# Expert down units lowered by VectorE, output tiles taken in couples, and a first square kept in PSUM, in a two-block transformer kernel

## The chip, the cores and the metric

The kernel runs on one core of one Trainium2 chip. The metric is the device time of one execution in microseconds (us); less is better. Five engines work beside each other and meet only at semaphores: TensorE (PE) multiplies, VectorE (DVE), ScalarE (ACT) and GpSimd (POOL) work on elements, and SyncE (SP) starts the transfers of weights. Matrix results lie in PSUM banks, everything else on the chip in SBUF.

## The reference, cut to what matters

Two blocks of two layers each work on 256 tokens of width 1024, one behind the other. The first block has modulated feed-forward layers around a short convolution and an attention; the second has in each layer a mixer, a cross-attention to a memory of 256 rows, and a feed-forward layer that is made of 16384 experts of one neuron each. Its last part is what the change touches most:

```python
def second_block(x, mem, ...):
    for l in range(DEPTH):
        x = x + head_group_mixer(rmsnorm(x, mix_norm[l]), w_in[l], ...)
        x = x + memory_cross_attn(rmsnorm(x, xa_norm[l]), rmsnorm(mem, mem_norm[l]), xa_wq[l], ...)
        x = x + peer_ffn(rmsnorm(x, peer_norm[l]), peer_wq[l], peer_keys[l], peer_u[l], peer_v[l])
    return rmsnorm(x, final_norm)

def peer_ffn(h, w_pq, sub_keys, expert_u, expert_v):
    q = (h @ w_pq).reshape(B, S, PEER_HEADS, 2, PEER_DQ // 2)
    ...                                    # the 16 best of 128 x 128 experts for each head
    def retrieve(args):
        hc, ic, gc = args
        u = jnp.take(expert_u, ic, axis=0)
        a = jnp.einsum('cd,chkd->chk', hc, u)
        w = gc * jax.nn.gelu(a, approximate=False)
        return jnp.einsum('chk,chkd->cd', w, jnp.take(expert_v, ic, axis=0))
```

`rmsnorm(x, g)` divides by the root of the mean of the squares of a token's 1024 values, so every norm needs a sum of squares over the whole residual.

## The kernel before

**Units.** All weights come as a stream of units, 128 x 1024 floats (512 KB), through four slots of the tile `raw`. A float32 product is made as three products of two rounded parts, `high` and `low`, of either side (lines 606 to 608: high times low, high times high, low times high), so each unit is split: ACT copies `raw` to the rounded `high` (line 1277) once the slot is free, then DVE (line 1765) or POOL (line 567) makes `low = raw - high`, and PE's `take()` waits for `low_ready`. Which engine lowers which units is a fixed split by count. In each layer of the second block the stream has 88 units of the routing part (`UNITS_ROUTED`), 128 of the experts' up stage and 128 of their down stage. DVE lowers the first four while the part before ends; POOL lowers the next 216 (`UNITS_POOL`), which reach to the fourth unit of the down stage; DVE lowers the rest.

**Experts.** All 128 x 128 experts are computed densely. The up stage (128 units) writes its activations to DRAM (`acts_spill`). The down stage (128 units, called d0 to d127 here) reads them back in pairs, one pair for two units, into `acts_in` (two buffers, 256 KB a transfer). DVE's `weigh(m, j)` (line 2452 twice, line 1765 once) multiplies the activations of one unit by `weight_of` and splits the product into `weighed_hi` and `weighed_lo`, which PE multiplies with the unit, 24 matmuls of 512 columns. There are two buffers of weighed values.

**The order around the change.** It is written out by hand, in loops on each engine's queue, and held together by counts. DVE's down loop does, in iteration n: wait until PE has used d(n), `weigh` unit n+2, lower one unit. SP's loop is

```python
                    sp.wait_ge(S["low_ready"], unit.value(1 - SLOTS))
...
                    for n in range(4):
                        issue(io["experts"][i * 4 + (layer * 256 + (NK + 8 + n))])
                        if n % 2:
...
                            acts_load(i * 2 + (3 + n // 2), 1 - n // 2)
```

where the first line is in `issue`: unit n of the stream is asked for only when unit n-4 has been lowered, since it takes that unit's slot. So SP's queue reads: raw d(8), raw d(9), acts pair 3, raw d(10), raw d(11), acts pair 4, and so on (pair p belongs to units 2p and 2p+1).

**Residuals.** `add_last` (line 1812 for the sum, line 1842 for `h_lo`) adds the last eight output tiles to the residual, tile by tile; ACT squares each tile, and DVE's `gather` (line 1758) sums the squares. The first projection behind a residual starts with `ready(k)`, which waits at each of its eight k-steps for the tile k of the new residual.

Of the kernel before, what the change touches and what calls it, by code (L numbers as in the profile page):

```python
# [20 lines left out]
P = 128  # L21
# [40 lines left out]
PAIRS = NK // 2  # L62


UNITS_POOL = UNITS_ROUTED + NK


FILL_SQUARES, FILL_INVERSE = {512: (5, 7), 256: (2, 7)}, (3, 7)
# [74 lines left out]
def two_blocks(nc, io):  # L143
# [6 lines left out]
    with ctx:  # L150
# [408 lines left out]
        @block.gpsimd  # L559
        def _(pool):  # L560
            T = tallies()
            all_t = list(T.values())

            def low_part(slot):
                col = slice(slot * UNIT, (slot + 1) * UNIT)
                pool.wait_ge(S["high_ready"], T["high_ready"].next())
                pool.tensor_tensor(low[:, col], raw[:, col], high[:, col].bitcast(f32), ALU.subtract)\  # L567
                    .then_inc(S["low_ready"], 1)

            def low_parts(units):  # L570
                with repeat(pool, units // SLOTS, all_t, {"high_ready": SLOTS}):
                    for slot in range(SLOTS):
                        low_part(slot)

            T["high_ready"].n = UNITS_1 + SLOTS
            T["head_ready"].n = 5
            for layer in range(LAYERS):

                pool.wait_ge(S["low_ready"], T["high_ready"].value())
                for slot in range(SLOTS):  # L580
                    low_part(slot)
                low_parts(UNITS_H - SLOTS)

                pool.wait_ge(S["head_ready"], T["head_ready"].next(4))
                for slot in range(SLOTS):
                    low_part(slot)
                low_parts(UNITS_POOL - UNITS_H - SLOTS)

                T["high_ready"].next(UNITS_2 - UNITS_POOL)


        @block.tensor
        def _(pe):
# [168 lines left out]
            def out_tiles(rhs, n, ready=None, gained=False):  # L762

                for o in range(KD):
# [3 lines left out]
                        pe.wait_ge(S["split"], T["split"].value(o - 1))  # L768
                    project(ps[4 + o % 2][:, 0:n], rhs, ready=None if o else ready)

            def to_sbuf(n, rhs, t, fresh=False, rows=0, between=None, ready=None):


                if T["evacuated"].n:
                    pe.wait_ge(S["evacuated"], T["evacuated"].value(-rows))
                first = T["evacuated"].n
                if fresh:
                    project_first([ps[u][:, 0:t] for u in range(4)], [rhs] * 4)
                for u in range(4 * fresh, n):
                    if u >= 4:  # L780
                        pe.wait_ge(S["evacuated"], T["evacuated"].at(first + u - 3))
                    project(ps[u % 4][:, 0:t], rhs, ready=None if u else ready)
                    if between:
                        between(u, first)
                T["evacuated"].next(n)
# [206 lines left out]
            for layer in range(LAYERS):  # L992
# [166 lines left out]
                for u in range(4):  # L1159
                    for c in query_tiles(u):  # L1160
                        if c == 15:
                            wait("tile_low", KD)
                        if c >= 4:
                            pe.wait_ge(S["split"], T["split"].at(split + c - 3))
                        project(ps[c % 4][:, 0:TOK], scaled_x, ready=None if c else tile_scaled)
                    if u == 0:
                        norm_sums(squares2, whole, alone=False)
                    pe.wait_ge(S["split"], T["split"].at(split + 4 * u + 4))
# [93 lines left out]
        def _(act):  # L1262
# [22 lines left out]
            T["gelu_done"].n = 2  # L1285
            T["spread"].n = 2

            def square(x, sq, k, cols):
                act.activation(sq[:, k, cols], x[:, k, cols], ACT.Square).then_inc(S["squared"], 1)

            def squares(x, sq, cols):
                for k in range(KD):
                    square(x, sq, k, cols)

            def residual_squares(x, sq, cols, units, table=True, gained=None):

# [3 lines left out]
                for o in range(KD):  # L1300
# [4 lines left out]
                    if gained:  # L1305
                        hi, gain_at = gained
                        act.activation(hi[:, o, :], x[:, o, :], ACT.Copy, scale=gain_at(o))                            .then_inc(S["normed"], 1)
                    square(x, sq, o, cols)
                    used(first)

            def roots(cols):
# [167 lines left out]
            for layer in range(LAYERS):  # L1479
# [4 lines left out]
                act.dma_start(tables_m, io["tables_m"]).then_inc(S["mix_loaded"], 16)  # L1484
                used(6)
                wait("mem_loaded", 16)
                squares(mem_raw, mem_squares, whole)
                used(4)
                roots(whole)
                used(8)  # L1490
# [217 lines left out]
        def _(dve):  # L1708
# [42 lines left out]
            def gather(sq, k, cols, part=None):  # L1751
# [2 lines left out]
                wait("squared")  # L1754
                if 1 <= k < KD - 1:
                    settle()
                    old, new = [sq[:, 0, cols] if part is None or k == end else part for end in (1, KD - 2)]
                    mark(dve.tensor_tensor(new, old, sq[:, k, cols], ALU.add))
                if k == KD - 2:
                    settle()  # L1760
# [84 lines left out]
            def add_last(layer, sub, cols, streams, units, x=x1, sq=squares1, gained=None, then=None):  # L1845


                for o in range(KD):
                    if then and o == KD - 1:
                        make_gain(*then)  # L1850
                    wait("unit_used", units)
                    add_tile(o % 2, o, layer, sub, streams, x)
                    if gained:

                        dve.wait_ge(S["residual_added"], T["residual_added"].value(o + 3))
                        lower_gained(o, x[:, o, :], gained, vecs2[:, o:o + 1])
                    low_parts(units - (then is not None and o == KD - 1))
                    gather(sq, o, cols if x is x1 else slice(0, TOK))

            def late_begin(slot):  # L1860
# [276 lines left out]
            for layer in range(LAYERS):  # L2137
# [321 lines left out]
                weigh(1, 1)  # L2459
                dve.wait_ge(S["low_ready"], T["high_ready"].value())  # L2460
                hold()
                with repeat(dve, NK // 4 - 1, all_t, {"unit_used": 4, "dve_step": 8, "high_ready": 4,
                                                      "acts_back0": 16, "acts_back1": 16}) as i:
                    for m in range(4):
                        wait("unit_used")
                        weigh(m + 2, i * 4 + (m + 2))
                        low_parts(1)
                for m in range(2):
                    wait("unit_used")
                    weigh(m + 2, NK - 2 + m)  # L2470
# [216 lines left out]
```

## Time and profile before

| | us |
|---|---|
| median of 3 runs | 3621.69 |
| lowest and highest of them | 3616.22 and 3624.16 |
| the profiled execution | 3620.47 |
| its span in the profile | 3618.7 |

The profiled execution is the one that the trace shows. Its span runs from the first instruction to the last; 1.8 us of the execution's time lie outside it. The profile counts 65624 instructions and a mean granted TensorE clock of 0.996 of full speed. Busy shares of an engine are over the whole span, in which stages with different limits follow each other.

### The profile page before, as it was taken

The page shows a single profiled execution, that of the slowest core. Times are in us where ns is not written, and L with a number is a line of the kernel's source. Part 1 is how long each engine was busy: PE and PEld are TensorE (multiplying, and loading weights), DVE is VectorE, ACT ScalarE, POOL GpSimd, SP SyncE. Part 2 cuts the span into 40 slices and gives each one's busy share as a digit, 9 for nine tenths or more (in the row PEclk, how much of TensorE's full clock was granted, in tenths as well). Part 3 has the DMA queues.
Part 4 walks back from the last instruction along what each step waited for, and adds up shares of the span by engine and source line. Part 5 has one row for each costly group of instructions (what it writes and reads, how often), then busy time and mean ns, then how long its engine had stood idle before and what let it go on. Part 6 is the DMA issues. An engine that isn't in the chain of part 4 may idle for free.

```text
span 3618.7 us, 65624 instructions
## 1 busy us (share of the span) xinstructions
PE 3559.0 (98%) x22742; PEld 3266.2 (90%) x22742; DVE 2606.5 (72%) x4691; ACT 1585.3 (44%) x2204; POOL 1028.0 (28%) x436
## 2 busy tenths in 40 slices
PE   9999999999999999999999999999999999999999
PEld 7888888888888879998999999888889999998887
DVE  7868787777874566645479676888743697668887
ACT  3223323223322355456555555444465555554443
POOL 0000000000000000045688777000267687881000
PEclk9999999999999999999999999999999999999999
DMA  7555544554543324663467666777745476667776
GB/s 254 187 168 164 168 134 146 168 186 146 174 157 101 104 71 145 197 215 117 148 188 234 222 220 227 247 249 254 244 148 159 146 240 215 220 226 240 253 252 211
DMA packets 203269, 682.64 MB, mean 189 GB/s; under 512 B 22497, under 2 KB 24673, under 8 KB 193889
## 3 DMA queue, kind: packets, MB, share of 16 engines
q1 hardware_dynamic: 174162, 570.31, 48.9%
q10 hardware_dynamic: 28944, 110.11, 8.7%
q8 instruction: 107, 1.75, 0.2%
q14 instruction: 56, 0.46, 0.0%
HBM read 643.63 MB, written 36.70 MB: 188 GB/s over the span
## 4 chain that ended last, share of the span: by engine, by line
PE 83%; DVE 9%; issue 2%; POOL 2%; DMA 2%; ACT 1%; SPq 0%; DVEq 0%; POOLq 0%; ACTq 0%
PE bank L606 25%; PE bank L607 25%; PE bank L608 25%; POOL low L567 2%; PE bank L1193 2%; DVE low L1765 1%; PE bank L820 1%; DVE best_p L2320 1%; DVE top_i L2320 1%; DMA acts_in<-acts_spill 1%; PE bank L798 1%; DVE best L2316 1%; DVE sums L2385 0%; DVE sums L2388 0%; DVE choice L2391 0%
## 5 line engine op out<-in xcount | busy, mean ns | idle before, releaser
L567 POOL TENSOR_TENSOR low<-raw,high 128x1024 fp32r<-128x1024 f32 x432 | 1027.8, 2385 | 2246.4 <-DVE low L1765 1920.2
L1277 ACT ACTIVATE high<-raw 128x1024 fp32r<-128x1024 f32 x1040 | 1092.0, 1056 | 1230.0 <-PE bank L608 870.7
L606 PE MATMUL bank<-h_lo,high 128*128 128x256 f32 (+1 forms) x4080 | 1250.2, 306 | 9.3 <-DVE h_lo L1842 3.2
L607 PE MATMUL bank<-h_hi,high 128*128 128x256 f32 (+1 forms) x4080 | 1246.0, 305 | 0.0
L608 PE MATMUL bank<-h_hi,low 128*128 128x256 f32 (+1 forms) x4080 | 1246.0, 305 | 0.0
L606 PEld LDWEIGHTS bank<-h_lo,high 128*128 128x128 f32 x4080 | 779.7, 191 | 45.0 <-issue 5.3
L607 PEld LDWEIGHTS bank<-h_hi,high 128*128 128x128 f32 x4080 | 779.7, 191 | 32.7 <-issue 0.7
L608 PEld LDWEIGHTS bank<-h_hi,low 128*128 128x128 f32 x4080 | 779.8, 191 | 32.1
L1765 DVE TENSOR_TENSOR low<-raw,high 128x1024 fp32r<-128x1024 f32 x612 | 732.3, 1218 | 30.8 <-ACT high L1277 29.5
L606 PE MATMUL bank<-low,weighed_hi 128*128 128x512 f32 x1024 | 390.5, 381 | 6.2 <-DVE weighed_lo L1765 6.2
L607 PE MATMUL bank<-high,weighed_hi 128*128 128x512 f32 x1024 | 389.5, 380 | 0.0
L608 PE MATMUL bank<-high,weighed_lo 128*128 128x512 f32 x1024 | 389.2, 380 | 0.0
L1868 DVE CUSTOM_DVE_ANT_0 late_junk<-late_raw,cond_rows 128x1024 f32<-128x1024 f32 x256 | 313.1, 1223 | 6.5
L606 PE MATMUL bank<-up_lo,high 128*128 128x512 f32 (+1 forms) x768 | 273.2, 356 | 3.2 <-DVE low L1765 1.7
L607 PE MATMUL bank<-up_hi,high 128*128 128x512 f32 (+1 forms) x768 | 272.8, 355 | 0.0
L608 PE MATMUL bank<-up_hi,low 128*128 128x512 f32 (+1 forms) x768 | 272.8, 355 | 0.0
L1611 ACT ACTIVATE acts_out<-bank 128x256 f32<-128x256 f32 x256 | 98.4, 384 | 329.5 <-PE bank L608 329.4
L606 PEld LDWEIGHTS bank<-low,weighed_hi 128*128 128x128 f32 x1024 | 194.1, 190 | 36.8 <-DVE weighed_lo L1765 4.9
L608 PEld LDWEIGHTS bank<-high,weighed_lo 128*128 128x128 f32 x1024 | 194.4, 190 | 27.9
L607 PEld LDWEIGHTS bank<-high,weighed_hi 128*128 128x128 f32 x1024 | 194.4, 190 | 27.3
L2432 DVE TENSOR_TENSOR weight_of<-bank,weight_of 128x512 f32 x128 | 88.4, 691 | 152.5 <-ACT weight_of L1645 151.5
L1812 DVE SCALAR_TENSOR_TENSOR x<-bank,mod,x 128x256 f32<-128x256 f32 (+1 forms) x136 | 60.6, 480 | 166.0 <-PE bank L608 164.7
(337 smaller groups left out, 4607.8 us busy)
## 6 DMA issues: line engine op xcount, KB each, us to landing
raw<-in_experts SPq DMA_DIRECT2D x512, 512.0 KB, 3.4
raw<-in_w SPq DMA_DIRECT2D x176, 512.0 KB, 4.2
late_raw<-in_mod_late ACTq DMA_DIRECT2D x64, 1024.0 KB, 4.9
acts_spill<-acts_out ACTq DMA_DIRECT2D x128, 256.0 KB, 2.3
acts_in<-acts_spill SPq DMA_DIRECT2D x128, 256.0 KB, 3.6
raw<-in_w_in SPq DMA_DIRECT2D x56, 512.0 KB, 4.2
raw<-in_w SPq DMA_DIRECT2D x64, 384.0 KB, 3.2
raw<-in_w SPq DMA_DIRECT2D x64, 320.0 KB, 3.6
```

The costliest lines, as they stand in the source:

```text
L567: pool.tensor_tensor(low[:, col], raw[:, col], high[:, col].bitcast(f32), ALU.subtract)\
L606: pe.matmul(out, a[0], b[1], start=start, stop=False, **more)
L607: pe.matmul(out, a[0], b[0], start=False, stop=False, **more)
L608: return pe.matmul(out, a[1], b[0], start=False, stop=stop, **more)
L1193: mm = pe.matmul(out, hot_rows[:, 1 + g % 2, q, :], hot_gated[:, g % 2, q].rearrange("p a n -> p n a"), start=True, stop=True)
L1277: act.activation(high[:, slot * UNIT:(slot + 1) * UNIT], raw[:, slot * UNIT:(slot + 1) * UNIT], ACT.Copy)\
L1611: act.activation(by_halves(acts_out[:, j % 4, :]), unpaired(ps[j % 2][:, 0:TOK]), ACT.Gelu)\
L1765: return dve.tensor_tensor(lo, whole, hi.bitcast(f32), ALU.subtract)
L1812: ins = dve.scalar_tensor_tensor(out=out, in0=bank, scalar=mod[:, bass.ds(j * 2 + col, 1)], in1=old, op0=ALU.mult, op1=ALU.add)
L1868: dve.tensor_tensor_reduce(out=late_junk, in0=late_raw[:, (2 * slot + u) * UNIT:(2 * slot + u + 1) * UNIT], in1=cond_rows[:, stream, :], s ...
L2320: mark(dve.max_index(where(g)[:, lo], values(g)[:, lo], src(g)))
L2432: dve.tensor_tensor(out, sums[:, 1], out, ALU.add).then_inc(S["spread_copied"], 1)
```

## The change

There are four edits.

- `UNITS_POOL` falls by three: POOL no longer lowers d1, d2 and d3 of each layer's down units, only d0. DVE lowers d1 and d2 ahead of its down loop, then one unit an iteration as before, which is now d(n+3) where it was d(n+4), and one more behind the loop.
- `project_couple` takes the first two output tiles behind a residual together, at six places (three in each layer of the second block: `w_in`, `xa_q`, `peer_q`): k-steps 0 to 6 of tile 0, 0 to 6 of tile 1, then step 7 of tile 0 and step 7 of tile 1.
- The square of the first residual tile goes to a PSUM bank in place of SBUF, where the sums are `squares2`, and likewise for the memory's squares; the first addition in `gather` then reads one operand from PSUM and one from SBUF.
- In `add_last` with `gained` (the last feed-forward layer of the first block) DVE lowers its two weight units ahead of `h_lo` for the first seven tiles; before, it lowered them behind it.

```diff
-UNITS_POOL = UNITS_ROUTED + NK
+UNITS_POOL = UNITS_ROUTED + NK - (SLOTS - 1)
...
-                low_parts(UNITS_POOL - UNITS_H - SLOTS)
+                low_parts(UNITS_POOL - 1 - UNITS_H - SLOTS)
+                low_part(0)
...
+            def project_couple(outs, rhs, ready):
+
+                w = [take() for _ in outs]
+
+                def tiles(n, ks):
+                    for k in ks:
+                        if n == 0:
+                            ready(k)
+                        mm = paired3(outs[n], [part[:, k * P:(k + 1) * P] for part in w[n]], rhs(k), k == 0, k == KD - 1)
+                    return mm
+
+                for n in range(len(outs)):
+                    tiles(n, range(KD - 1))
+                for n in range(len(outs)):
+                    tiles(n, (KD - 1,)).then_inc(unit_used, 1)
...
+                if ready:
+                    project_couple([ps[u][:, 0:t] for u in range(2)], rhs, ready)
                 for u in range(4 * fresh, n):
...
-                    project(ps[u % 4][:, 0:t], rhs, ready=None if u else ready)
+                    if not ready or u >= 2:
+                        project(ps[u % 4][:, 0:t], rhs)
...
-                        project(ps[c % 4][:, 0:TOK], scaled_x, ready=None if c else tile_scaled)
+                        if c == 0:
+                            project_couple([ps[n][:, 0:TOK] for n in range(2)], scaled_x, tile_scaled)
+                        elif c > 1:
+                            project(ps[c % 4][:, 0:TOK], scaled_x)
...
-            def square(x, sq, k, cols):
-                act.activation(sq[:, k, cols], x[:, k, cols], ACT.Square).then_inc(S["squared"], 1)
...
+            def square(x, sq, k, cols, first=None):
+                out = first if first is not None and k == 0 else sq[:, k, cols]
+                act.activation(out, x[:, k, cols], ACT.Square).then_inc(S["squared"], 1)
...
-                    square(x, sq, o, cols)
+                    square(x, sq, o, cols, ps[7][:, TOK:2 * TOK] if sq is squares2 else None)
...
-                squares(mem_raw, mem_squares, whole)
+                squares(mem_raw, mem_squares, whole, ps[7][:, TOK:2 * TOK])
...
+                    if gained and o < KD - 1:
+                        low_parts(units)
                     if gained:
...
-                    low_parts(units - (then is not None and o == KD - 1))
+                    if not gained or o == KD - 1:
+                        low_parts(units - (then is not None and o == KD - 1))
...
                 dve.wait_ge(S["low_ready"], T["high_ready"].value())
                 hold()
+                low_parts(SLOTS - 2)
                 with repeat(dve, NK // 4 - 1, all_t, {"unit_used": 4, "dve_step": 8, "high_ready": 4,
                                                       "acts_back0": 16, "acts_back1": 16}) as i:
                     for m in range(4):
                         wait("unit_used")
                         weigh(m + 2, i * 4 + (m + 2))
                         low_parts(1)
+                low_parts(1)
```

DVE's queue at the start of the down stage reads as follows before: the second `weigh` ahead of the loop, the wait for POOL's last `low`, and the loop's first iteration, with lines of the kernel before.

```order
L2452 TENSOR_TENSOR weighed_hi<-acts_in,weight_of 128x256
L2452 TENSOR_TENSOR weighed<-acts_in,weight_of 128x256
L1765 TENSOR_TENSOR weighed_lo<-weighed,weighed_hi 128x256 [waits dve_step]
L1725 MEMSET idle 128x1 [waits low_ready]
L129 UNCONDITIONAL_BRANCH
L129 ISA
L1713 ISA [waits unit_used]
L2452 ISA [waits acts_back1]
L2452 TENSOR_TENSOR weighed_hi<-acts_in,weight_of 128x256
L2452 TENSOR_TENSOR weighed<-acts_in,weight_of 128x256
L1765 TENSOR_TENSOR weighed_lo<-weighed,weighed_hi 128x256 [waits dve_step]
L1765 TENSOR_TENSOR low<-raw,high 128x1024 [waits high_ready]
```

The same place in the changed kernel, with its own line numbers (2480 is `weigh`, 1790 is `lower`):

```order
L2480 TENSOR_TENSOR weighed<-acts_in,weight_of 128x256
L1790 TENSOR_TENSOR weighed_lo<-weighed,weighed_hi 128x256 [waits dve_step]
L1749 MEMSET idle 128x1 [waits low_ready]
L1790 TENSOR_TENSOR low<-raw,high 128x1024 [waits high_ready] x2
L129 UNCONDITIONAL_BRANCH
L129 ISA
L1737 ISA [waits unit_used]
L2480 ISA [waits acts_back1]
L2480 TENSOR_TENSOR weighed_hi<-acts_in,weight_of 128x256
L2480 TENSOR_TENSOR weighed<-acts_in,weight_of 128x256
L1790 TENSOR_TENSOR weighed_lo<-weighed,weighed_hi 128x256 [waits dve_step]
L1790 TENSOR_TENSOR low<-raw,high 128x1024 [waits high_ready]
```

Two `low` of DVE have come in ahead of the loop; the loop's rows are the same, but its first `low` is now that of d3 and was that of d4.

SP's loop, the half that ends in an odd pair, has the same rows before and after; a transfer of `raw` waits for `low_ready`, and the transfer of `acts_in` stands behind both of them in the queue.

```order
L454 ISA [waits low_ready]
L454 DMA raw<-in_experts 128x1024
L454 ISA [waits low_ready]
L454 DMA raw<-in_experts 128x1024
L529 ISA [waits spilled1]
L529 DMA acts_in<-acts_spill 128x512
```

Nothing moved on SP; what moved is the place on DVE at which the awaited `low` is made.

In `add_last` with `gained`, DVE's rows for one output tile are before (x_77 is the new residual `x2`, x_52 the old one `x1`, squares_79 the sums of squares):

```order
L1812 SCALAR_TENSOR_TENSOR x_77<-bank,mod,x_52 128x256 [waits unit_used]
L1842 SCALAR_TENSOR_TENSOR h_lo<-x_77,vecs,h_hi 128x256 [waits normed,residual_added]
L1765 TENSOR_TENSOR low<-raw,high 128x1024 [waits high_ready] x2
L1758 TENSOR_TENSOR squares_79<-squares_79 128x256 [waits dve_step,squared]
L1812 SCALAR_TENSOR_TENSOR x_77<-bank,mod,x_52 128x256 [waits unit_used]
```

and in the changed kernel:

```order
L1837 SCALAR_TENSOR_TENSOR x_77<-bank,mod,x_52 128x256 [waits unit_used]
L1790 TENSOR_TENSOR low<-raw,high 128x1024 [waits high_ready] x2
L1867 SCALAR_TENSOR_TENSOR h_lo<-x_77,vecs,h_hi 128x256 [waits normed,residual_added]
L1783 TENSOR_TENSOR squares_79<-squares_79 128x256 [waits dve_step,squared]
L1837 SCALAR_TENSOR_TENSOR x_77<-bank,mod,x_52 128x256 [waits unit_used]
```

The two `low` have moved ahead of `h_lo`, which waits for ACT.

## Rows read from the trace of the kernel before

**Rows 1.** The page: span, and the first row of its busy times.

```profile
span 3618.7 us, 65624 instructions
PE 3559.0 (98%) x22742; PEld 3266.2 (90%) x22742; DVE 2606.5 (72%) x4691; ACT 1585.3 (44%) x2204; POOL 1028.0 (28%) x436
```

**Rows 2.** VectorE's rows from 2251: start us, us, engine, line, operation, tiles.

```profile
2251.42 2.60 DVE L2452 TENSOR_TENSOR weighed_hi<-acts_in,weight_of 128x256 fp32r<-128x256 f32 x1
2253.94 2.58 DVE L2452 TENSOR_TENSOR weighed<-acts_in,weight_of 128x256 f32<-128x256 f32 x1
...
2256.97 0.42 DVE L2452 TENSOR_TENSOR weighed_hi<-acts_in,weight_of 128x256 fp32r<-128x256 f32 x1
```

**Rows 3.** GpSimd's row at the same time; in brackets the idle time before it.

```profile
2251.18 5.05 POOL L567 TENSOR_TENSOR low<-raw,high 128x1024 fp32r<-128x1024 f32 x2 [0.75 <-ACT high L1277]
```

**Rows 4.** TensorE's rows at the same time.

```profile
2257.02 0.48 PE L606 MATMUL bank<-low,weighed_hi 128*128 128x512 f32 x1 [2.02 <-DVE weighed_lo L1765]
...
2259.30 0.63 PE L608 MATMUL bank<-high,weighed_lo 128*128 128x512 f32 x1
```

**Rows 5.** Windows: us, busy by engine, then granted clock, DMA share, GB/s.

```profile
2258.40:2261.80 3.40, 3.40 (x9) 2.69 (x8) 1.35 (x3) 0.55 (x1) 0.00 (x0) 0.50 0.73 263
...
2264.00:2577.00 313.00, 312.32 (x1445) 272.26 (x1444) 277.31 (x480) 128.65 (x122) 0.00 (x0) 1.00 0.76 253
...
3577.00:3580.00 3.00, 3.00 (x15) 2.62 (x15) 2.97 (x6) 0.40 (x1) 0.00 (x0) 1.00 0.45 128
```

**Rows 6.** VectorE's rows in the down loop, from 2262.

```profile
2262.51 1.22 DVE L1765 TENSOR_TENSOR low<-raw,high 128x1024 fp32r<-128x1024 f32 x1
2264.40 0.42 DVE L2452 TENSOR_TENSOR weighed_hi<-acts_in,weight_of 128x256 fp32r<-128x256 f32 x1 [0.67 <-PE bank L608]
...
2265.54 1.22 DVE L1765 TENSOR_TENSOR low<-raw,high 128x1024 fp32r<-128x1024 f32 x1
...
2269.60 0.42 DVE L2452 TENSOR_TENSOR weighed_hi<-acts_in,weight_of 128x256 fp32r<-128x256 f32 x1 [0.34 <-PE bank L608]
```

**Rows 7.** SyncE's transfer of activations in that stretch (time of the issue).

```profile
2264.55 0.33 SPq L529 DMA_DIRECT2D acts_in<-acts_spill  x1
```

**Rows 8.** The tile `acts_in`: waits for its transfers (us, times), time to landing.

```profile
  DMA acts_in<-acts_spill: 11.2, 11
DMA to landing us min/median/max: 2.7/3.6/7.1
```

**Rows 9.** The chain that ended last, 2370 to 2380: start us, us, what.

```profile
2371.73 1.23 DVE low L1765
...
2373.64 5.45 DMA acts_in<-acts_spill
...
2379.23 0.10 DVE weighed_hi L2452
```

**Rows 10.** VectorE near the end of the first layer's down loop.

```profile
2577.55 0.43 DVE L2452 TENSOR_TENSOR weighed_hi<-acts_in,weight_of 128x256 fp32r<-128x256 f32 x1 [0.68 <-DMA acts_in<-acts_spill]
```

**Rows 11.** TensorE's waits from 1500 to 1600: us in total, times, longest.

```profile
PE bank L606 <- DVE low L1765: 1.7, 4, 1.1
PE bank L606 <- issue: 1.3, 1, 1.3
PE bank L606 <- DVE h_lo L1842: 0.6, 1, 0.6
```

**Rows 12.** TensorE's waits for GpSimd's `low` in the whole span.

```profile
PE bank L606 <- POOL low L567: 2.1, 2, 1.0
```

**Rows 13.** Line 1758, `gather`: duration in ns (least, median, most), first and last start.

```profile
L1758 DVE TENSOR_TENSOR bank<-bank,h x16: 420/422/424, 1744.3 to 2838.9; 128x256 f32<-128x256 f32 x16
...
L1758 DVE TENSOR_TENSOR bank<-h x4: 1872/1875/1879, 1740.6 to 2827.6; 128x256 f32<-128x256 f32 x4
```

**Rows 14.** TensorE's waits from 1740 to 1750.

```profile
PE bank L606 <- issue: 0.5, 1, 0.5
```

**Rows 15.** TensorE's waits for `weighed_lo` from 3570 to 3582.

```profile
PE bank L606 <- DVE weighed_lo L1765: 1.5, 1, 1.5
```

More of the change, by code:

```diff
@@ L1286, in _, with squares @@
             T["spread"].n = 2
-            def square(x, sq, k, cols):
-                act.activation(sq[:, k, cols], x[:, k, cols], ACT.Square).then_inc(S["squared"], 1)
-            def squares(x, sq, cols):
+            def square(x, sq, k, cols, first=None):
+                out = first if first is not None and k == 0 else sq[:, k, cols]
+                act.activation(out, x[:, k, cols], ACT.Square).then_inc(S["squared"], 1)
+            def squares(x, sq, cols, first=None):
                 for k in range(KD):
-                    square(x, sq, k, cols)
+                    square(x, sq, k, cols, first)
             def residual_squares(x, sq, cols, units, table=True, gained=None):
@@ L1756, in gather @@
                     settle()
-                    old, new = [sq[:, 0, cols] if part is None or k == end else part for end in (1, KD - 2)]
+                    old = sq[:, 0, cols] if part is None else part
+                    new = sq[:, 0, cols] if part is None or k == KD - 2 else part
                     mark(dve.tensor_tensor(new, old, sq[:, k, cols], ALU.add))
```

## The prediction

> **What bounds the kernel now.** I began with the page. PE is busy for 3559.0 of 3618.7 us [rows 1], so the time is PE's work plus some 60 us in which it stands still, and an edit gains only where it removes one of those stops. It loses wherever it makes PE wait. I therefore listed PE's stops by what ended them, and read the rows around each place that an edit touches.
>
> The largest stop that the edits touch is at the start of each layer's down stage. PE stands still for 2.02 us at 2257.02 because `weighed_lo` of d1 is late [rows 4]. VectorE's rows say why: the two multiplications of that `weigh` took 2.60 and 2.58 us, where the same instruction takes 0.42 a moment later [rows 2]. They ran while POOL lowered two units from 2251.18 to 2256.23 [rows 3]. Then a second price follows. For 3.4 us the granted clock was 0.50 [rows 5], that is 1.2 GHz and not 2.4, and a matmul took 0.63 us [rows 4]. At half speed 3.4 us of work is 1.7 us late.
>
> The down loop behind it is where most of the changed instructions lie: 313 us in layer 0, with PE busy for 312.32 of them at a granted clock of 1.00 [rows 5]. PE is the limit there, but the transfers of activations are not far from it: of 128, eleven made VectorE wait, for 11.2 us in all [rows 8].
>
> **The down stage after the change: what it gains.** POOL no longer works beside VectorE while d1 is weighed. The second `weigh` should then take what a `weigh` takes in the loop, 1.14 us from its start to the start of the `low` behind it (2264.40 to 2265.54) [rows 6]. VectorE now has two `low` of 1.22 us each [rows 6] to do ahead of the loop. So the loop's first `weigh` starts at 2251.42 + 1.14 + 2 x 1.22 = 2255.0, and not at 2256.97 [rows 2], 1.9 us earlier. Layer 1 runs the same code, so I count twice that, -3.8 us. PE's stop and the slow clock behind it should go as well. They only give that gain if the loop then follows PE's pace; they are kept for a rival.
>
> **The down stage: what it loses.** This is the large term, and it is not in any instruction that is added or taken away. The loop's rows are the same before and after, but the `low` in iteration n is d(n+3) now and was d(n+4). Follow one pair of activations with that. SP asks for pair k+1 only behind raw d(2k+5) in its queue, and raw d(2k+5) waits until d(2k+1) has been lowered. Units 2k+2 and 2k+3 need that pair, and `weigh(2k+2)` is the first to.
>
> Before, d(2k+1) is lowered behind `weigh(2k-1)`. The rows show it for k = 2: the `low` at 2262.51 is d5, SP asks for pair 3 at 2264.55 [rows 7], and `weigh(6)` starts at 2269.60 [rows 6], 5.05 us later. After, d(2k+1) is lowered behind `weigh(2k)`. For k = 2 that is the `low` at 2265.54 [rows 6]. And `weigh(2k)` had itself to wait for pair k. So each pair of activations is asked for only after the pair before it has arrived and been used, and the steps from one to the next stand in a ring, which nothing shortens:
>
> - from the start of `weigh(2k)` to the start of the `low` behind it 1.14 us (2264.40 to 2265.54) [rows 6];
> - the `low` 1.22 us [rows 6];
> - from its end to the issue of the pair, with the raw unit's issue ahead of it on SP: 2262.51 + 1.22 = 2263.73 to 2264.55 is 0.82 us [rows 6, 7], and 2371.73 + 1.23 = 2372.96 to 2373.64 is 0.68 [rows 9]; I take 0.75;
> - from issue to landing 3.6 us, the median of 128 [rows 8];
> - from landing to the start of the next `weigh` 2373.64 + 5.45 = 2379.09 to 2379.23, 0.14 us [rows 9].
>
> The ring takes 1.14 + 1.22 + 0.75 + 3.6 + 0.14 = 6.85 us for two units. Today `weigh(2)` starts at 2256.97 [rows 2] and `weigh(124)` at 2577.55 [rows 10], 61 pairs in 320.58 us, 5.255 us a pair, which is PE's pace. The difference of 1.595 us, 61 times in each of two layers, is +194.6 us. Behind the last of these, pair 63 waits for a count of weighed units alone, so it is outside the ring.
>
> The uncertain step is the landing. It is 2.7 us at the least and 7.1 at the most [rows 8], and 5.45 in one case of the chain [rows 9]. Each 0.1 us is worth 12.2 us. The starved loop moves the same bytes in 6.85 us and not in 5.255, so the 16 transfer engines, 0.76 busy now [rows 5], would be busy for 0.58, which speaks for a landing somewhat below the median; the long ones pull a mean above it, and here every one counts. I take 3.6 itself, and 3.1 and 4.0 as the likely ends for a mean: -61 and +49 us.
>
> **The other edits.** In the stretch from 1500 to 1600 PE stops for 1.7 us at `low` of VectorE, 1.3 at "issue" and 0.6 at `h_lo` [rows 11]. This is the residual that ends block 1 and the first projection of block 2. VectorE there stands at `h_lo`, which waits for ACT, with the next two weight units unlowered behind it. With the `low` ahead, the wait for ACT is covered by 2.4 us of own work, and the couple puts seven k-steps of tile 1 ahead of the one k-step that needs the last residual tile. I take all of it: -3.6 us; the low bound of the gain is 0, if VectorE is simply late.
>
> At the other five couples PE shows no stop that the couple could fill, so I cost them at nothing. What hides the price is the lead of POOL: the first unit's slot is released 21 matmuls later, and POOL lowers its successor later. PE waited for POOL's `low` twice in the whole span, 1.0 us at most [rows 12]. Were that lead gone, five such waits would cost +5 us.
>
> The first addition of `gather` takes 1.875 us four times, where one with a PSUM operand takes 0.42 [rows 13]. At the first of them PE stops for 0.5 us [rows 14], since its last transposed tile comes late; four such stops are -2.0 us. Nothing that follows takes that place, because ACT's write to PSUM replaces one to SBUF. The memory's squares are summed far from PE's path, so there I count 0.
>
> **Sum.** The profiled execution took 3620.5 us, 1.2 below the median: 3620.5 + 194.6 - 3.8 - 3.6 - 2.0 = 3805.7. With 1.2 for the median that is 3806.9; I give **3806**.
>
> **The rivals.** *The ring does not close, and only the gains remain (other side).* It would need a landing of 5.255 - 3.25 = 2.0 us or less, or an order on SP that is not the one I read. Then the gains are 3.6 and 2.0 as above, and 2.0 + 1.7 in each layer for PE's stop and the half clock: 3621.7 - 13.0 = **3609**. Against it: of 128 landings none took less than 2.7 us [rows 8], and SP's rows put the pair behind the raw unit. Chance 5 in 100.
>
> *The landing is short.* A loop with gaps leaves the queue empty, and every pair could land as the fastest did, in 2.7 us [rows 8]. The ring is then 5.95 us and the time 3806 - 122 x 0.9 = **3696**. Against it: each pair is still asked for right behind 512 KB of weights, and only the fastest of 128 took 2.7. Chance 7 in 100. The Trainium skill has a formula that would go further ("DMA: Bandwidth & Descriptors", "Anatomy of one DMA"): some 2.0 us and a size-dependent part, bytes over 436e3 for each us. Worked out as an estimate for 256 KB it is 2.6 us, and the total by it would be 3684 us; the page fits it to transfers that GpSimd issues, and this trace's median of 3.6 for SyncE's does not agree.
>
> *The clock falls.* The starved loop makes PE stop once in a pair, for about 6.85 - 5.2 = 1.6 us. Behind a stop of 2.02 us the granted clock was 0.50 [rows 4, 5], but at the end of the second layer's loop, behind one of 1.5 us at the same instruction [rows 15], it stayed 1.00 [rows 5]; 1.6 lies nearer to the latter. A single 3.4 us at half clock costs 1.7 us, about what PE stands still in a pair anyway, so it could be hidden. If half the pairs ran wholly at 1.2 GHz, where the 48 matmuls would take twice PE's 5.2 us, 10.4, the extra is 61 x 3.55 = 217 us: **4023**. Chance 6 in 100. The Trainium skill describes this course ("TensorE: Matmul & The Clock Gate", "HAM oscillation"): waits for transfers between short runs of matmuls throttle the clock again and again.
>
> *No change beyond the noise.* The landing would have to be 2.1 us in the mean; chance 1 in 100.
>
> **How the numbers follow.** The forecast of a closed ring with a median landing holds 81 in 100, and its range by the landing is 3806 - 61 = 3745 to 3806 + 54 = 3860, the upper end with the 5 us of the couples. The other cases have 19 in 100 and stay outside, so this is the range. This kernel's measurement tells about 0.2% (7 us) from no change. Slower are the forecast, the short landing and the fallen clock, 94 in 100; faster is the open ring, 5; the same 1.
>
> **What would show it.** In the changed profile: starts of every second `weighed_hi` 6.85 us apart; VectorE waiting for the transfers of `acts_in` about 120 times for some 240 us, where it is 11 times and 11.2 us; PE waiting for `weighed_lo` about 120 times for some 190 us; the time in the two down loops only, and all other stages as now or shorter. POOL would have 426 `low` and VectorE 618 on that line, with no `weigh` of 2.6 us left and no stop and half clock at the stage's start; no addition of 1.875 us on bank tiles; PE's waits between 1500 and 1600 below 1 us. I am wrong if `weigh` keeps 5.25 us a pair, or if SP asks for a pair ahead of the `low` that I put in front of it.

## The result, and the profile after

The changed kernel took 3800.34 us (median of 6 runs, 3790.07 to 3802.86). The kernel before took 3622.93 in 6 runs beside it (3614.43 to 3625.55). The ratio is 1.0489, with a 95% interval from 1.0471 to 1.0507: the change makes the kernel 4.9% slower, by some 177 us.

The page of the profile after, first the span and the busy times, which answer to [rows 1]:

```profile
span 3798.0 us, 65550 instructions
PE 3589.2 (95%) x22742; PEld 3259.8 (86%) x22742; DVE 2587.0 (68%) x4697; ACT 1583.0 (42%) x2204; POOL 1010.9 (27%) x430
```

PE has the same 22742 matmuls but its share falls from 98% to 95%. VectorE has six instructions more and GpSimd six fewer; the only busy time that grows is PE's, by 30 us, without added work: the view lets the last matmul ahead of a stop run on to its modelled end, 0.16 us longer than in a row of matmuls, and the first one behind a stop takes 0.1 us longer, some 120 times. So the time went into waiting. The list of waits of all engines says whose (engine, line, what it waited for, us in total, times, longest):

```profile
DVE weighed_hi L2480 <- DMA acts_in<-acts_spill: 200.9, 93, 6.3
...
PE bank L607 <- DVE weighed_lo L1790: 159.3, 119, 5.4
...
DVE weighed_hi L2480 <- PE bank L609: 69.8, 33, 2.7
```

VectorE's waits for the pairs of activations have risen from 11 to 93 [rows 8]. Of the 33 that the view puts down to PE, 29 are the same waits: `weigh` waits for PE and for the pair, and the view names one of them. In the trace, each of the 61 pairs in each layer (pairs 2 to 62) is weighed 0.14 us behind its landing, with nothing in between; before, 1.15 and 1.21 us lay between them in the median of the two layers. PE then waits for `weighed_lo` once in a pair, 1.34 us in the mean.

The chain that ended last, from 2400 on (start us, us, what), shows the ring; it answers to [rows 9]:

```profile
2399.87 1.23 DVE low L1790
...
2401.26 0.33 SPq L454
...
2401.78 3.77 DMA acts_in<-acts_spill
...
2405.70 0.10 DVE weighed_hi L2480
...
2406.86 1.21 DVE low L1790
...
2408.87 3.35 DMA acts_in<-acts_spill
...
2412.36 0.11 DVE weighed_hi L2480
```

No PE appears in it. Over the whole loop PE has 11% of this chain in the first layer and 17% in the second, where it had 89% in the first before; the chain comes to PE now where the view books the wait for a pair on PE. Each transfer begins some 0.75 us after a `low`, and that `low` 1.14 us after a `weigh` which began when the transfer before had landed. From one `weigh` to the next it is 2412.36 - 2405.70 = 6.66 us here.

VectorE's rows of `weigh(2)` and `weigh(124)` in the two layers (start us, us):

```profile
2250.35 0.42 DVE L2480 TENSOR_TENSOR weighed_hi<-acts_in,weight_of 128x256 fp32r<-128x256 f32 x1 [1.27 <-PE bank L609]
...
2663.52 0.42 DVE L2480 TENSOR_TENSOR weighed_hi<-acts_in,weight_of 128x256 fp32r<-128x256 f32 x1 [2.16 <-DMA acts_in<-acts_spill]
...
3360.13 0.42 DVE L2480 TENSOR_TENSOR weighed_hi<-acts_in,weight_of 128x256 fp32r<-128x256 f32 x1 [1.26 <-PE bank L609]
...
3777.28 0.42 DVE L2480 TENSOR_TENSOR weighed_hi<-acts_in,weight_of 128x256 fp32r<-128x256 f32 x1 [2.21 <-PE bank L609]
```

That is 413.17 and 417.15 us for 61 pairs, 6.77 and 6.84 a pair, where it was 320.58 [rows 2, 10] and, in the second layer (3275.39 to 3595.38), 319.99. The loss in the two loops is 92.6 + 97.2 = 189.8 us. Over the whole down stages, from the first matmul with `weighed_hi` to the last, it is 184.5: 336.8 became 428.2 and 340.6 became 433.7. The rest of the span is 5 us shorter.

The windows of these two stages (us, busy by engine, granted clock, DMA share, GB/s):

```profile
2247.30:2675.50 428.20, 348.99 (x1537) 286.52 (x1537) 290.56 (x508) 137.72 (x132) 0.00 (x0) 1.00 0.58 198
3357.10:3790.80 433.70, 352.35 (x1570) 290.39 (x1568) 288.23 (x508) 135.21 (x132) 0.00 (x0) 0.99 0.56 191
```

The clock is at 2.4 GHz nearly throughout, and the transfer engines are less busy than before (0.76 in [rows 5]). Neither the clock nor the bytes are the limit.

### The profile page after: what moved, and what is told of

It reads as the page before. It is cut to its first block, busy times and chain, and to the rows that moved or that the text cites. A ratio compares the mean times of both kernels' runs of the same rounds, so it can differ in the third digit from the quotient of the medians.

```text
span 3798.0 us, 65550 instructions
## 1 busy us (share of the span) xinstructions
PE 3589.2 (95%) x22742; PEld 3259.8 (86%) x22742; DVE 2587.0 (68%) x4697; ACT 1583.0 (42%) x2204; POOL 1010.9 (27%) x430
## 4 chain that ended last, share of the span: by engine, by line
PE 68%; DVE 13%; DMA 10%; issue 4%; POOL 2%; SPq 2%; ACT 1%; DVEq 0%; POOLq 0%; ACTq 0%
PE bank L607 20%; PE bank L609 20%; PE bank L608 20%; DMA acts_in<-acts_spill 9%; DVE low L1790 4%; POOL low L567 2%; PE bank L1216 2%; DVE weighed L2480 1%; SPq L454 1%; PE bank L840 1%; DVE best_p L2348 1%; DVE top_i L2348 1%; PE bank L818 1%; DVE best L2344 1%; ACT high L1300 1%
## 5 line engine op out<-in xcount | busy, mean ns | idle before, releaser
L567 POOL TENSOR_TENSOR low<-raw,high 128x1024 fp32r<-128x1024 f32 x426 | 1010.7, 2380 | 2341.1 <-ACT high L1300 2307.8
L607 PE MATMUL bank<-low,weighed_hi 128*128 128x512 f32 x1024 | 401.6, 392 | 160.6 <-DVE weighed_lo L1790 159.3
L2480 DVE TENSOR_TENSOR weighed_hi<-acts_in,weight_of 128x256 fp32r<-128x256 f32 x256 | 107.9, 421 | 271.1 <-DMA acts_in<-acts_spill 200.9
```

Source lines behind the costliest of these rows:

```text
L607: pe.matmul(out, a[0], b[1], start=start, stop=False, **more)
L2480: mark(dve.tensor_tensor(out, acts_in[:, m % 4, :], weight_of[:, j, :], ALU.mult))
```

## The experiments

**Where the loss lies.** The first edit was undone alone in the changed kernel, and made alone in the kernel before. Undoing it, cut to what matters:

```diff
-UNITS_POOL = UNITS_ROUTED + NK - (SLOTS - 1)
+UNITS_POOL = UNITS_ROUTED + NK
...
-                low_parts(SLOTS - 2)
...
-                low_parts(1)
```

> The changed kernel with the first edit undone alone: GpSimd lowers d1 to d3 again and VectorE lowers d(n+4) in iteration n. Ring theory: all of the loss lies in that edit, so the two down stages take 337 and 341 us as before the change, and what remains are the gains of the other three edits, 3.6 and 2.0 us: about 3617, within 0.2% of the kernel before. Rival, that the couples or the PSUM square bring part of the loss: clearly above 3625.

> The kernel before with the first edit alone. Ring theory: +185 us in the two down stages, so about 3806, some 5.6 us above the whole change. Rival, that the edits work together in the loss: below 3790.

Without the edit the time was 3613.88 (ratio to before 0.9983, interval 0.9974 to 0.9992); with it alone 3806.25 (1.0513, 1.0494 to 1.0532). Both as the ring theory has it: all of the loss is in this edit, and the other three together give back about 6 us.

**Opening the ring.** Three kernels keep GpSimd at d0 alone and all of VectorE's instructions, and differ in where the gate of a pair lies. In the first, SyncE's loop asks for the pair ahead of the second raw unit:

```diff
-                        issue(io["experts"][i * 4 + (layer * 256 + (NK + 8 + n))])
                         if n % 2:
                             acts_load(i * 2 + (3 + n // 2), 1 - n // 2)
+                        issue(io["experts"][i * 4 + (layer * 256 + (NK + 8 + n))])
```

> The changed kernel with one line of SyncE's queue moved: the pair of activations is asked for ahead of the second raw unit and not behind it, so that it waits for the low of d(2k) and no longer for that of d(2k+1). VectorE does exactly what it does in the changed kernel. Ring theory: the ring is open, weigh keeps PE's 5.25 us a pair, and the gains show: about 3609. Rival, that PE waits because each low comes one unit nearer to its use, or because VectorE has more to lower: stays at about 3800.

In the second, VectorE lowers d3 ahead of the loop as well:

```diff
-                low_parts(SLOTS - 2)
+                low_parts(SLOTS - 1)
...
                         low_parts(1)
-                low_parts(1)
```

> The changed kernel with d3 lowered by VectorE ahead of the loop too (three low there, none behind the loop), so that iteration n lowers d(n+4) as before the change; GpSimd still lowers only d0. Ring theory: the pair is asked for one iteration earlier again, 5.25 us a pair, no slow weigh at the start: 3622.9 - 3.6 - 2.0 - 2 x 3.7 = about 3610, 0.35% below the kernel before. Rival, that the three low a layer which VectorE has taken over are what costs: stays at about 3800. Rival, that the clock behind the stop at the start has nothing to do with that stop: about 3613.

They took 3608.30 (0.9968, 0.9958 to 0.9978) and 3608.59 (0.9968, 0.9955 to 0.9980). So the same 618 `low` on VectorE cost nothing when the gate lies one iteration earlier, and the one unit less of lead that `low` has over PE in the first of the two costs nothing either. Both rivals fall. The tile `acts_in` in the second:

```profile
  DVE weighed_hi L2480: 14.4, 12
...
DMA to landing us min/median/max: 2.7/3.5/6.6
```

The landing is as long as in the changed kernel, but it is waited for 12 times and not in every pair. The two repairs were not tried together: the pair would then be asked for while VectorE may still read the buffer that it goes into.

In the third kernel the two steps of VectorE's iteration change places:

```diff
                         wait("unit_used")
-                        weigh(m + 2, i * 4 + (m + 2))
                         low_parts(1)
+                        weigh(m + 2, i * 4 + (m + 2))
```

> The changed kernel with the two steps of VectorE's iteration swapped: lower d(n+3), then weigh unit n+2. The pair still waits for the low of d(2k+1), but that low no longer stands behind weigh(2k). Ring theory: the ring is open, at PE's pace for most pairs; now each weigh comes 1.22 us later behind PE's release, and low and weigh together take 2.36 us of the 2.58 that PE needs for a unit, so long landings reach PE more often: between 3608 and 3630. Rival, that the gate on d(2k+1) as such costs: about 3800.

It took 3644.71 (1.0075, 1.0058 to 1.0092). The ring is open (a pair is waited for in 9 of 122 cases), so the order inside the iteration is what had closed it. But the expected range was missed by 15 us, because of another loop that I had priced without its hand-offs. VectorE's rows:

```profile
2404.01 1.23 DVE L1790 TENSOR_TENSOR low<-raw,high 128x1024 fp32r<-128x1024 f32 x1 [0.52 <-PE bank L609]
2405.15 0.42 DVE L2480 TENSOR_TENSOR weighed_hi<-acts_in,weight_of 128x256 fp32r<-128x256 f32 x1
...
2405.93 0.42 DVE L1790 TENSOR_TENSOR weighed_lo<-weighed,weighed_hi 128x256 fp32r<-128x256 f32 x1
```

From the start of `low`, which PE's release of a unit starts, to the end of `weighed_lo` (2406.35) it is 2.34 us of work; with the way from PE to VectorE and back it is more than the 2.58 us that PE needs for the unit in between. The trace has a pair of units every 5.47 us in the median, where PE alone needs 5.17.

**Is the price the sum of the ring?** Three kernels change one step of the ring each. The pair overtakes the raw unit, but waits for the same `low`:

```diff
-                        issue(io["experts"][i * 4 + (layer * 256 + (NK + 8 + n))])
                         if n % 2:
+                            sp.wait_ge(S["low_ready"], unit.value(1 - SLOTS))
                             acts_load(i * 2 + (3 + n // 2), 1 - n // 2)
+                        issue(io["experts"][i * 4 + (layer * 256 + (NK + 8 + n))])
```

> The changed kernel, with the pair of activations still waiting for the low of d(2k+1), as in the changed kernel, but asked for just ahead of raw d(2k+5) and not just behind it. This tells apart what the earlier gate gave in acts_first from what the earlier place in the queue gave. Ring theory: the ring stays closed but loses the raw unit's issue (about 0.5 us) and the part of the landing that is spent behind 512 KB; with a landing of 2.7 us, the shortest seen, 1.14 + 1.22 + 0.2 + 2.7 + 0.14 = 5.4 us a pair, about 3608 + 122 x 0.15 = 3626. If the landing does not depend on what is ahead, 3.4 us, 6.1 us a pair: about 3712. Rival, that the gate does not matter and only the place in the queue does: 3608.

It took 3645.79 (1.0078, 1.0061 to 1.0095), dearer than the 3626 that I had worked out, and far from 3712 and from 3608. Its tile `acts_in`:

```profile
  DVE weighed_hi L2479: 104.9, 121
...
DMA to landing us min/median/max: 2.5/2.7/5.9
```

The ring is still closed, with 121 waits, but the landing is 2.7 us. So of the 3.5 us, 0.8 are spent behind the 512 KB of the raw unit that stands ahead in the queue. I had missed two things. One is the tail: the mean of the landings is 2.73 and 2.80 us, and the pair is 5.46 and 5.53 in the mean. The other is the pace that I compared with: the open loop of `acts_first` takes 5.19 and 5.23 a pair and not 5.25. With both it is 3608 + 122 x 0.285 = 3643.

The pair one raw unit later:

```diff
-                acts_load(2, 0, 0)
...
-                        if n % 2:
...
-                            acts_load(i * 2 + (3 + n // 2), 1 - n // 2)
+                        if n % 2 == 0:
+                            acts_load(i * 2 + (2 + n // 2), n // 2)
+                acts_load(PAIRS - 2, 0, 0)
```

> The changed kernel with the pair asked for one raw unit later on SyncE's queue, so that it waits for the low of d(2k+2), one iteration later. Ring theory: the weigh of the odd unit and one more low come into the ring, 2.27 us by the changed kernel's rows (2406.84 to 2409.10), 6.8 + 2.27 = 9.1 us a pair and 3800 + 122 x 2.27 = 4077. Rival of the clock: PE would now stand still for nearly 4 us in each pair; if each such stop is followed by half clock, the granted clock of the two stages falls well below 1.00, but it does not add to the ring, since PE's 3.4 slow us have room in the pair: the same 4077. If PE at half clock came onto the ring, the pair would take 10.3 us and the time would be 4230.

One run took 4061.96, 15 us below the sum. TensorE's rows behind one of its stops, and two windows:

```profile
2407.80 0.48 PE L605 MATMUL bank<-low,weighed_hi 128*128 128x512 f32 x1 [3.37 <-DVE weighed_lo L1788]
...
2408.91 0.63 PE L605 MATMUL bank<-low,weighed_hi 128*128 128x512 f32 x1
```

```profile
2406.80:2410.20 3.40, 2.40 (x7) 1.92 (x8) 3.33 (x8) 0.00 (x0) 0.00 (x0) 0.70 0.13 17
...
2417.00:2420.00 3.00, 3.00 (x16) 2.62 (x15) 2.86 (x5) 0.40 (x1) 0.00 (x0) 1.00 0.39 117
```

Here the clock does fall to 1.2 GHz behind a stop of 3.37 us, and a matmul takes 0.63 us; behind the next stop, of 1.71 us, it stays at 2.4. Over each of the two down stages the mean granted clock is 0.88. The pair nevertheless takes 8.94 and 9.02 us in the mean, the sum of the ring and no more: the slow clock is hidden, since PE needs only 5.2 us of a pair at full speed.

Half of the pair's transfer:

```diff
-                    sp.dma_start(acts_in[:, 2 * slot:2 * slot + 2, :], acts_dram[pair]).then_inc(S[f"acts_back{slot}"], 16)
+                    sp.dma_start(acts_in[:, 2 * slot:2 * slot + units, :], acts_dram[pair][:, 0:units, :])\
+                        .then_inc(S[f"acts_back{slot}"], 16)
...
-                            acts_load(i * 2 + (3 + n // 2), 1 - n // 2)
+                            acts_load(i * 2 + (3 + n // 2), 1 - n // 2, units=1)
```

> The changed kernel with only the first half of each pair's transfer in the loop (128 KB in place of 256 KB; the second unit of a pair is weighed with activations from an earlier pair, so the output is not the reference's). Nothing else in the ring changes. Ring theory: the period falls by exactly what the landing falls by; with a landing of 3.2 us in place of 3.5 it is 3800 - 122 x 0.3 = 3763. Rival, that the starved stage is bound by the bytes of its transfers: 128 of 1280 KB less a pair, 10% of 6.8 us, 3717.

One run took 3749.95. The tile `acts_in`:

```profile
DMA to landing us min/median/max: 2.8/3.1/5.3
```

The landing fell by 0.35 us in the median, and by 0.35 and 0.42 in the mean of the two layers, which is what counts: 61 x 0.77 = 47 us of the 50 that were gained follow from that. A limit by bytes would have given 3717.

The four periods, and that of the kernel before, beside the sum of their steps, from the times of `weigh`, issue and landing in each trace (medians, of the two layers where there are two figures):

| kernel | `weigh` to issue | landing | to the next `weigh` | sum | period |
|---|---|---|---|---|---|
| before | 0.36, 0.42 | 3.61, 3.55 | 1.15, 1.21 | 5.12, 5.18 | 5.16, 5.19 |
| changed | 3.11 | 3.48, 3.50 | 0.14 | 6.73, 6.75 | 6.71, 6.73 |
| pair overtakes | 2.58 | 2.68, 2.69 | 0.14 | 5.40, 5.41 | 5.40, 5.41 |
| half of the pair | 3.11 | 3.17, 3.13 | 0.14 | 6.42, 6.38 | 6.40, 6.38 |
| pair later | 5.32 | 3.43, 3.46 | 0.14 | 8.89, 8.92 | 8.92, 8.97 |

The sum gives each period within 0.05 us, but it must, since the three steps are all of the time from one `weigh` to the next; it does so in the kernel before too, whose ring is open. What shows the closed ring is the step between landing and `weigh`: it has over a us of room before, and 0.14 us, without room, in the other four. There a step that is made shorter or longer moves the period by its whole amount: 0.53 and 0.80 us less make the pair 1.32 shorter, and 2.21 us more make it 2.2 longer.

**The small edits.** The repaired first edit in the kernel before (the edit of `three_ahead`, without the other three):

> The kernel before with the repaired form of the first edit alone: VectorE lowers d1, d2 and d3 ahead of the down loop, GpSimd only d0, and iteration n lowers d(n+4) as before. Prices what the edit could give where it does not close the ring: PE's stop of 2.0 us at the start of each down stage and the half clock behind it, 1.7 us, twice: -7.4 us, about 3612. Rival, that the half clock comes anyway: -4 us. By the runs so far, three_ahead less undo_lows, -5.

It took 3612.11 (0.9979, 0.9970 to 0.9989), as forecast. In its trace neither stage begins with a stop of 2 us, and there is no half clock in the two stages; the longest wait for `weighed_lo` in the whole span is 0.9 us. Which part of the 8 us is the clock's, the interval cannot tell.

The other three edits, each alone in the kernel before:

> The kernel before with the fourth edit alone: in the last feed-forward layer of block 1 VectorE lowers its two weight units ahead of the wait for ACT. If the order on VectorE is what makes PE stop there, PE's waits for low (1.7 us) and the one at issue (1.3) between 1500 and 1600 vanish and the 0.6 for h_lo stays, since that is what the couples are for.

> The kernel before with the couples alone. Only the 0.6 us for h_lo between 1500 and 1600 should vanish; the waits for low stay. At the other five places PE's waits are the same as before, the three for h_lo at the start of the second layer (2.6 us together) too, since they come at the first, third and fifth k-step of the first tile, ahead of where the couple changes the order.

> The kernel before with the PSUM square alone. The four additions of 1.875 us on bank tiles become 0.42, and PE's four stops at issue of 0.5 us behind them vanish; nothing else changes, about -2 us, too little for the time to show.

With the early `low` alone, TensorE's waits from 1500 to 1600 are

```profile
PE bank L606 <- DVE sb_k L2154: 0.5, 1, 0.5
PE bank L606 <- DVE h_lo L1842: 0.2, 1, 0.2
```

and with the couples alone

```profile
PE bank L606 <- DVE low L1787: 4.0, 5, 2.3
PE bank L606 <- DVE sb_k L2173: 0.5, 1, 0.5
```

The first removes all but 0.2 us of [rows 11]. The couples alone gain nothing there: the 0.6 us for `h_lo` and the 1.3 at issue are gone, but the waits for `low`, which I had expected to stay at 1.7, have grown to 4.0. A couple takes two units at once, so PE stands still 2.3 us at its start for the second `low`, which is late in any case. At the start of the second layer the three waits for `h_lo` (2.6 us together) are the same in all of these kernels. The PSUM square works: line 1760 of that kernel (duration in ns: least, median, most) has no slow addition on bank tiles left, [rows 13], and the four stops as in [rows 14] are gone.

```profile
L1760 DVE TENSOR_TENSOR bank<-bank,h x20: 421/423/427, 1739.8 to 2832.3; 128x256 f32<-128x256 f32 x20
```

The single times, 3611.93, 3622.08 and 3614.90, lie in or just below the range of the kernel before (3612.16 to 3626.51 in 15 runs) and settle nothing at this size; the rows do.

## Why the prediction was right, point by point

- **The ring** was the whole of it, and each step came out as worked out: 6.85 us a pair were forecast, 6.77 and 6.84 measured; +194.6 us forecast, 189.8 measured. The three steps on VectorE and SyncE were put at 3.11 us and took 3.11. The landing was 3.5 us in the median and 3.53 and 3.59 in the mean of the two layers, where I had taken 3.6.
- **The landing was in part luck.** A mean is what counts, and I took the median of the open loop. The means of that loop were 3.90 and 3.65 us, by which the forecast would have been some 20 us higher. I had named the two effects, a queue with gaps and the long landings, and worked out neither; that they cancel to within 0.04 us is nothing that I knew. The range allowed for it.
- **The matmuls of a unit** are 12 of 512 columns, 24 in a pair, and not 24 and 48 as stated ahead of the result. The 2.58 and 5.2 us beside them were measured as times, so no term changes.
- **The start of the stage.** From PE's first matmul of the stage to `weigh(2)` it was 4.72 us in the first layer (2252.25 to 2256.97) and is 3.02 (2247.33 to 2250.35): 1.7 earlier, and 1.9 was forecast. The second layer gives 1.71. No `weigh` of 2.6 us is left; its multiplications take 0.43 at most. The third `weigh` now waits 1.27 us for PE to release d0, which my sum left out.
- **The early `low` and the couples.** The size, 3.6, was right, but the division was not: 3.4 belong to the early `low`, and the couples, which I credited with 0.6, have 0.2 left to gain. As forecast they cost nothing at the five other places.
- **The PSUM square**: four stops of about 0.5 us gone, as forecast.
- **PE's and VectorE's waits** were forecast at 190 and 240 us. PE's 159.3 is less because the view counts a stop from the modelled end of a matmul, 0.38 us after its start, where matmuls follow each other every 0.216; counted from start to start it is 183. VectorE's is 200.9, and 270.7 with those that the view books on PE. My 240 was below what my own terms give: 6.85 less twice 1.14 + 1.22 is 2.13 us a pair, 260 in all.
- **The rivals.** The open ring did not come, but the two kernels that open it took 3608.3 and 3608.6, where 3609 was worked out for it. The short landing of 2.7 us came only where the pair stood ahead of the raw unit; the objection I had to it, the 512 KB ahead in the queue, is what the runs showed. The fallen clock did not come (1.00 and 0.99). Where it came, in `pair_later`, it was hidden in a ring of 8.9 us; whole pairs at half clock, on which the 217 us rest, came in no run.
- **The forecast** was 3806 against 3800.3. Of the 6 us between them, 5 are the landing's: 0.04 us less in the mean, 122 times.

## What to carry to other kernels

Where one queue's requests are released by a count that another engine makes, moving that engine's work by one iteration changes how many iterations lie between a request and its use, even though no instruction is added to the loop. Follow one item all the way round: if its request now stands behind the use of the item before it, the latency of the transfer is paid in every turn, and the price is the sum of the ring less the old pace, times the turns. The cure here was to move the gate back; no work had to be taken away.

## What the runs showed of the hardware that was not expected

The landing of a 256 KB transfer depended on what was ahead of it in SyncE's queue: 2.7 us in the median with nothing just issued ahead of it (`pair_overtakes`), 3.5 behind a 512 KB unit (the changed kernel), and still 3.1 for 128 KB behind such a unit (`half_pair`). The Trainium skill ("DMA: Bandwidth & Descriptors", "Anatomy of one DMA") has a formula, fitted to transfers that GpSimd issues, by which I had estimated 2.6 us for 256 KB. The estimate is near the first of these three, and not near that of a transfer that stands behind another.

The half clock is no fixed companion of a stop. In the changed kernel PE stands still for 1.94 us up to 2954.6, and 2.8 us later the window reads

```profile
2957.40:2960.80 3.40, 3.40 (x20) 3.40 (x20) 3.36 (x22) 2.21 (x3) 0.39 (x1) 0.59 0.50 154
```

and as long behind the same stop of the kernel before, which ends at 2869.8

```profile
2872.60:2876.00 3.40, 3.40 (x32) 3.40 (x32) 3.36 (x22) 2.76 (x5) 0.99 (x1) 1.00 0.48 154
```

Both stops wait for `p_q_lo`, a tile of the routing part, and are of nearly the same length (1.94 and 1.92 us); one is followed by a mean granted clock of 0.59 and the other by 1.00. The same holds for the stop at the start of the down stage, behind which the prediction counted half clock in both layers. In `undo_lows`, where it lasts 2.04 us in each layer, the windows from 1.4 us behind it read

```profile
2251.90:2255.30 3.40, 3.40 (x17) 3.00 (x16) 2.64 (x5) 1.06 (x1) 0.00 (x0) 1.00 0.75 264
3269.30:3272.70 3.40, 3.40 (x9) 2.69 (x8) 1.33 (x3) 0.53 (x1) 0.00 (x0) 0.50 0.78 264
```

In the traces of the five kernels that have this stop, half clock followed it in 7 of 10 cases; in all 14 traces it followed the stop for `p_q_lo` in 21 of 28. What decides it is not shown. One such stretch of 3.4 us costs half of that, some 1.7 us, which is as much as the smaller edits here.

An addition or product on VectorE with both operands in SBUF took 1.875 to 2.6 us where it came right behind the start of a `low` on GpSimd [rows 2, 3, 13], and 0.42 where one operand lay in PSUM or GpSimd stood still. It is not slow work but a wait. The slow addition of [rows 13] and GpSimd's `low` beside it, in the kernel before:

```profile
1739.83 2.39 POOL L567 TENSOR_TENSOR low<-raw,high 128x1024 fp32r<-128x1024 f32 x1 [0.29 <-ACT high L1277]
1740.63 1.88 DVE L1758 TENSOR_TENSOR bank<-h 128x256 f32<-128x256 f32 x1
```

The addition ends at 1742.51, 0.29 us behind the end of the `low` at 1742.22. The two slow multiplications of [rows 2] end 0.28 us behind theirs. So the price is what is left of GpSimd's instruction when VectorE's begins. The Trainium skill ("GPSIMD Engine Reference", "Specifications") says that GpSimd shares its SBUF interfaces with VectorE, with contention where an instruction has two SBUF inputs; these rows agree.
